# Hybrid decoder layer with 32 experts: token and weight of each slot from a table in memory, two more weight slots doubled, another order of loads

## The chip, the cores and the metric

One core of a Trainium2 chip runs the whole program. The metric is the device time of one execution in microseconds (us), as the median over runs. The engines are TensorE (PE), VectorE (DVE), ScalarE (ACT), GpSimd (POOL) and SyncE (SP), which here only issues transfers.

## What is computed

One decoder layer on 256 tokens of width 1024, all in float32. After an attention part (8 heads with a sliding window, 8 with block-sparse attention, a common output projection) comes a mixture of experts, which takes most of the time:

```python
glog = (h @ w_rg) + b_rg                      # 4 groups, top 1
elog = ((h @ w_re) + b_re)                    # 32 experts, top 2 inside the group
w = gw * jax.nn.softmax(top_v, axis=-1)       # weight of each token's two experts
...
return (jax.nn.silu(xb @ w_g[e]) * (xb @ w_u[e])) @ w_d[e]   # 1024 -> 512 -> 1024, each expert on its tokens
...
x = x + hier_moe(hf, ...)
gate = jax.nn.sigmoid(rms_norm(x, ple_norm[i]) @ w_ple_gate[i])
x = x + gate * rms_norm(p[i] @ w_ple_proj[i], ple_out_norm[i])
```

## The kernel before

**Expert pairs.** The 32 experts are taken as 16 pairs. An expert has 64 slots, so a pair has 128, one a partition. (If an expert had more than 64 tokens, the 16 pairs would run again in further rounds, up to 4; with these inputs one round runs.) A pair's weights are twelve loads of 1 MB, numbered by use: 0 to 3 gate, 4 to 7 up, 8 to 11 down (`expert_slot`). `ring` holds one place for each of the twelve. Loads 4 to 11 (`TWICE`) have a second place, used by odd pairs, in buffers that the attention part has left (`place`). SyncE's queue issues all loads in program order (`pair_loads`): each waits until TensorE has read what stood in its place, in the pair before (single places) or two pairs before (doubled ones), counted by `slots_read`. The order inside a pair is `TWICE_FIRST` (4 to 11, then 0 to 3) up to pair 9, `BETWEEN` (4 to 7, 0 to 3, 8 to 11) for pairs 10 and 11, and `BY_USE` (0 to 11) from pair 12.

**One pair on TensorE** (`pair_step`): first half of gate (L765); the row product of the next pair (L739); two mixes of the pair before (L806); second half of gate; a mix; up; a mix; transposes of the activations (L792); transposes of the next pair's token rows, first half (L748); transposes of the slot weights (L798); the token rows' second half; down (L779). After pair 8 `project_p` (L700) is inserted once. TensorE's queue is in order.

**Which token sits in which slot.** VectorE compares a slot counter with each token's rank in its expert (`select`, L1365), which gives a 0/1 matrix `sel` of tokens by slots. TensorE multiplies it by the token numbers (`row_of_slot`, L739), VectorE turns the result into a row index (`find_rows`, L1472), and GpSimd clears `x_slots` (L459) and gathers the 128 rows from `h_rows` in HBM by an indirect DMA (`rows_by_slot`, L463). VectorE multiplies `sel` by the weights (`weigh`, L1373), TensorE transposes that (L798), ScalarE copies it to `swT` (L1085), and the mixes multiply `swT` by the pair's output and add it to the tokens (L806, L1461). Pair 0 gets its tokens by a product with `sel` (`gather_first`, L708), not by a DMA.

**Ahead of pair 0** stand, in an order written out by hand, attention of two token halves (j = 0, 1), the output projection (L600), the router (`route`, L1385 to L1410, `route_weights` L1416 to L1420) and the ranks. **Behind pair 15** come the last mixes, loads of `w_ple_gate` into ring places 8 to 11, their scaling by GpSimd (L478) and the gate products (L884). Line 567 is the probabilities' transposes (`prob_transposes`), line 431 GpSimd's scaling of the probabilities ahead of them, line 397 a small load on GpSimd's queue, line 362 the stores of the result.

Of the kernel before, what the change touches and what calls it, by code (L numbers as in the profile page):

```python
# [28 lines left out]
P = 128  # L29
# [25 lines left out]
def build_program(nc, t, out):  # L55
# [15 lines left out]
    TWICE = range(4, RING)  # L71
    LEAD_TURNS = 4
# [3 lines left out]
    BETWEEN = (4, 5, 6, 7, 0, 1, 2, 3, 8, 9, 10, 11)  # L76
# [4 lines left out]
    scratch = nc.dram_tensor("bias_scratch", (16, TOEP), F32, kind="Internal")  # L81
    h_rows = nc.dram_tensor("h_rows", (T, D), F32, kind="Internal").ap()
    ctx = ExitStack()
    with ctx:
# [3 lines left out]
        def sem(name):  # L88
# [5 lines left out]
        wo_space = sb("wo_space", [P, 8192])  # L94
        w_out_sb = wo_space[:, :].rearrange("p (k n) -> p k n", k=KD)
# [32 lines left out]
        w_out_place = wo_space[:, 0:2048]  # L128
        swT = wo_space[:, 2048:2304]
        key = wo_space[:, 2304:2560].rearrange("p (j r e) -> p j r e", j=NT, r=ROUNDS_MAX)  # L130
        sel = wo_space[:, 2560:2816].rearrange("p (j e s) -> p j e s", j=NT, e=2)
        selw = wo_space[:, 2816:3072].rearrange("p (j e s) -> p j e s", j=NT, e=2)
        silu = wo_space[:, 3072:3584]
        pT = wo_space[:, 3584:4096].rearrange("p (k t) -> p k t", k=KP)

        act = wo_space[:, 4096:4608]
        actT = wo_space[:, 4608:5120].rearrange("p (m s) -> p m s", m=MF)
        xTe = wo_space[:, 5120:6144].rearrange("p (k s) -> p k s", k=KD)
        y_sb = wo_space[:, 6144:7168]
        p_sb = wo_space[:, 6144:6656].rearrange("p (j c) -> p j c", j=NT)  # L140
        x_slots = wo_space[:, 7168:8192]
# [5 lines left out]
        gB = ring[:, 5, 0:D]  # L147

# [5 lines left out]
        token = sb("token", [P, NT])  # L154
# [27 lines left out]
        weight = sb("weight", [P, NT, ROUNDS_MAX, E])  # L182
# [29 lines left out]
        r_max, r_exp, member_ready, rank_mm, key_ready, n_ready = (sem(n) for n in (  # L212
            "r_max", "r_exp", "member_ready", "rank_mm", "key_ready", "n_ready"))
# [3 lines left out]
        h_out, row_mm, row_ready, rows_clear, rows_asked, rows_in = (sem(n) for n in (  # L217
            "h_out", "row_mm", "row_ready", "rows_clear", "rows_asked", "rows_in"))
# [68 lines left out]
        def _(sp):  # L287
# [41 lines left out]
            def pair_loads(i, pair, odd, slots=TWICE_FIRST):  # L329
                for s in slots:  # L330
                    sp.wait_ge(slots_read, RING * (i - (2 if s in TWICE else 1)) + (s + 1))
                    if s == 8:
                        sp.sem_inc(pair_asked, 1)
# [1239 lines left out]
```

## Time and profile before

| | us |
|---|---|
| median of 3 runs | 616.78 (616.75 to 619.54) |
| profiled execution, its own time | 614.52 |
| span from first to last instruction | 612.6 |
| TensorE busy | 583.7 (95%) |
| VectorE, ScalarE, GpSimd busy | 149.9, 132.1, 86.6 |
| moved from HBM | 229.15 MB |

The profile is of one execution. Times in its views count from the span's start. TensorE's busy time counts instructions in flight, so a busy TensorE is not one at its peak. A weight load of the matmul (PEld) is shown apart from the matmul (PE).

### The profile page before, as it was taken

How to read it: one execution, taken by the hardware profiler on the slowest of the kernel's cores; microseconds unless marked ns; L12 is line 12 of the kernel's file. 1: busy time of each engine (PE TensorE's matmuls, PEld its weight loads, DVE VectorE, ACT ScalarE, POOL GpSimd, SP SyncE). 2: the span in 40 equal slices, each digit the busy share in tenths (PEclk: the TensorE clock that was granted, in tenths of full speed). 3: DMA queues.
4: the chain of work that ended last, by engine and by line, in shares of the span. 5: the costliest groups of instructions: out<-in, count | busy, mean ns of one | idle time of the engine just before them, and what ended most of it. 6: DMA issues, size and time to landing. Idle time of an engine off the chain costs nothing.

```text
span 612.6 us, 7320 instructions
## 1 busy us (share of the span) xinstructions
PE 583.7 (95%) x2498; PEld 239.2 (39%) x2498; DVE 149.9 (24%) x349; ACT 132.1 (22%) x353; POOL 86.6 (14%) x79
## 2 busy tenths in 40 slices
PE   6999989999999999997979799899999999999997
PEld 3454455734333333333333333333433333333445
DVE  1054863521121211121202020111121120211242
ACT  2029456412102020202020203120201202020131
POOL 1223331021011010101010101010101101000510
PEclk9999999999999999999999999999999999999999
DMA  8999947799999999999999999999899999999701
GB/s 344 293 233 347 420 167 285 282 354 423 419 421 421 419 423 420 422 420 422 419 423 420 422 420 420 370 423 421 351 381 424 422 419 421 421 422 419 304 17 52
DMA packets 37615, 225.54 MB, mean 368 GB/s; under 512 B 5513, under 2 KB 8145, under 8 KB 13020
## 3 DMA queue, kind: packets, MB, share of 16 engines
q1 hardware_dynamic: 32416, 218.90, 87.9%
q10 hardware_dynamic: 2812, 4.34, 2.5%
q0 software_dynamic: 2368, 2.06, 1.2%
q8 instruction: 10, 0.16, 0.1%
q14 instruction: 9, 0.07, 0.0%
HBM read 229.15 MB, written 2.12 MB: 378 GB/s over the span
## 4 chain that ended last, share of the span: by engine, by line
PE 75%; DMA 18%; DVE 4%; ACT 1%; issue 1%; POOL 0%; SPq 0%; DVEq 0%; ACTq 0%; POOLq 0%
PE bank L765 29%; DMA ring<-in_w_exp_gate 17%; PE bank L779 14%; PE bank L806 8%; PE bank L508 6%; PE bank L884 5%; PE bank L600 3%; PE bank L748 2%; PE bank L700 1%; PE bank L792 1%; PE bank L739 1%; PE bank L578 1%; DMA ring<-in_w_in 1%; PE bank L567 1%; PE bank L553 1%
## 5 line engine op out<-in xcount | busy, mean ns | idle before, releaser
L765 PE MATMUL bank<-ring,wo_space 128*64 128x512 f32 x768 | 172.9, 596 | 12.7 <-DMA ring<-in_w_exp_gate 9.9
L765 PEld LDWEIGHTS bank<-ring,wo_space 128*64 128x64 f32 x768 | 53.5, 137 | 126.0 <-issue 125.3
L806 PE MATMUL bank<-wo_space 128*128 128x512 f32 x128 | 66.9, 627 | 0.0
L1461 DVE TENSOR_TENSOR xs<-xs,bank 128x512 f32<-128x512 f32 x64 | 43.9, 687 | 80.2 <-PE bank L806 80.2
L779 PE MATMUL bank<-pg_space,wo_space 128*64 128x512 f32 x256 | 56.7, 595 | 0.1
L459 POOL TENSOR_TENSOR wo_space<-zero 128x1024 f32<-128x1024 f32 x15 | 28.2, 1883 | 201.7 <-PE bank L748 194.1
L779 PE MATMUL bank<-ring,wo_space 128*64 128x512 f32 x256 | 56.7, 595 | 0.0
L1079 ACT ACTIVATE wo_space<-bank 128x512 f32<-128x512 f32 x16 | 9.6, 597 | 174.0 <-PE bank L765 174.0
L508 PE MATMUL bank<-ring,xo_space 128*128 128x512 f32 x96 | 45.4, 624 | 0.7 <-DMA ring<-in_w_in 0.7
L1465 DVE COPY wo_space<-bank 128x512 f32<-128x512 f32 x16 | 11.1, 691 | 129.2 <-PE bank L779 129.2
L1081 ACT COPY wo_space<-bank 128x512 f32<-128x512 f32 x16 | 9.4, 586 | 143.8 <-PE bank L792 143.8
L463 POOL DMA_INDIRECT wo_space<-h_rows,token_row x15 | 15.7, 1044 | 166.9 <-DVE token_row L1472 166.9
L1071 ACT ACTIVATE wo_space<-bank,g_ffn 128x128 f32<-128x128 f32 x128 | 37.2, 398 | 2.3 <-PE bank L708 2.3
L1493 DVE TENSOR_TENSOR wo_space<-wo_space,bank 128x512 f32<-128x512 f32 x16 | 11.0, 688 | 106.0 <-PE bank L765 106.0
L806 PEld LDWEIGHTS bank<-wo_space 128*128 128x128 f32 x128 | 20.6, 189 | 34.6 <-issue 34.6
L779 PEld LDWEIGHTS bank<-pg_space,wo_space 128*64 128x64 f32 x256 | 18.0, 137 | 33.1 <-issue 33.1
L779 PEld LDWEIGHTS bank<-ring,wo_space 128*64 128x64 f32 x256 | 17.6, 137 | 33.4 <-issue 33.4
L600 PE MATMUL bank<-wo_space,xo_space 128*128 128x512 f32 x64 | 29.2, 598 | 0.3 <-ACT xo_space L983 0.3
L765 PE MATMUL bank<-wo_space 128*64 128x512 f32 x64 | 29.2, 598 | 0.0
L765 PE MATMUL bank<-xo_space,wo_space 128*64 128x512 f32 x64 | 29.2, 598 | 0.0
L765 PE MATMUL bank<-qh_space,wo_space 128*64 128x512 f32 x64 | 28.8, 592 | 0.0
L765 PE MATMUL bank<-qn_space,wo_space 128*64 128x512 f32 x64 | 28.8, 592 | 0.0
(188 smaller groups left out, 498.9 us busy)
## 6 DMA issues: line engine op xcount, KB each, us to landing
ring<-in_w_exp_gate SPq DMA_DIRECT2D x64, 1024.0 KB, 15.9
ring<-in_w_exp_up SPq DMA_DIRECT2D x32, 1024.0 KB, 18.6
ring<-in_w_exp_down SPq DMA_DIRECT2D x32, 1024.0 KB, 18.6
pg_space<-in_w_exp_down SPq DMA_DIRECT2D x32, 1024.0 KB, 21.2
qn_space<-in_w_exp_up SPq DMA_DIRECT2D x8, 1024.0 KB, 20.9
wo_space<-in_w_exp_up SPq DMA_DIRECT2D x8, 1024.0 KB, 19.0
qh_space<-in_w_exp_up SPq DMA_DIRECT2D x8, 1024.0 KB, 18.6
xo_space<-in_w_exp_up SPq DMA_DIRECT2D x8, 1024.0 KB, 17.0
```

The costliest lines, as they stand in the source:

```text
L459: pool.tensor_tensor(x_slots, zeros, zeros, ALU.mult).then_inc(rows_clear, 1)
L463: pool.indirect_dma_start(x_slots, None, h_rows, bass.IndirectOffsetOnAxis(ap=token_row[:, 0:1], axis=0), bounds_check=T - 1, oob_is_err=F ...
L508: mm = pe.matmul(bank[:, 3 * j + n, :], xT[j][:, k, :], w_in_sb[:, k, n * 512:(n + 1) * 512], start=(k == 0), stop=(k == KD - 1))
L600: mm = pe.matmul(bank[:, PJ_BANKS[j][g][n], :], oT[j][:, g, i, :], w_out_sb[:, 4 * g + i, n * 512:(n + 1) * 512], start=(i == 0), stop=(i ...
L748: mm = pe.transpose(bank[:, b, k * P:(k + 1) * P], x_slots[:, (4 * b + k) * P:(4 * b + k + 1) * P], ident[:, :])
L765: mm = pe.matmul(bank[e * SLOTS:(e + 1) * SLOTS, 2 + part, :], xTe[:, 4 * half + k, e * SLOTS:(e + 1) * SLOTS], w[e][:, k, :], start=(half ...
L779: mm = pe.matmul(bank[e * SLOTS:(e + 1) * SLOTS, 6 + n, :], actT[:, m, e * SLOTS:(e + 1) * SLOTS], w[e][:, m % 2, n * 512:(n + 1) * 512], ...
L806: pe.matmul(bank[:, 4 * j + n, :], swT[:, j * P:(j + 1) * P], y_sb[:, n * 512:(n + 1) * 512], start=True, stop=True).then_inc(mix_mm, 1)
L884: mm = pe.matmul(bank[:, b, 0:width], xfT[:, j, k, :], w_pg[:, k, c0:c0 + width], start=(k == 0), stop=(k == KD - 1))
L1071: actv.mul(xTe[:, 4 * b + k, :], bank[:, b, k * P:(k + 1) * P], g_ffn[:, 4 * b + k:4 * b + k + 1]).then_inc(xte_ready, 1)
L1461: V.tensor_tensor(xn, xn, bank[:, 4 * j + n, :], ALU.add).then_inc(mix_added, 1)
L1465: V.tensor_copy(y_sb[:, 512:1024], bank[:, 7, :]).then_inc(y1_ready, 1)
```

## The change

Token and weight of each slot are no longer made in each pair. VectorE works out, for each token and each of its two experts, the place of that slot in a table of 128 slot rows by 64 columns (16 pairs in 4 rounds), each entry two float32 numbers: token and weight. GpSimd first stores an empty table in HBM, then writes the entries by four indirect DMAs (two token halves, two experts), waits for them, and reads the table into SBUF. In each pair VectorE copies the pair's column to `slot_now`, casts the next pair's tokens to the row index, and builds `swT` by one comparison with a token counter. `row_of_slot`, `weight_transposes` and ScalarE's copy of `swT` go; `silu` and `act` share a place. Loads 2 and 3 are doubled too (a new buffer `spare`, and a second quarter of the output projection's buffer); `TWICE_FIRST` (2 to 11, 0, 1) now ends at pair 5, `BETWEEN` (2, 3, 0, 1, 4 to 11) stands at pairs 6 and 7, `BY_USE` from pair 8. One output projection is moved ahead of a group of transposes in the attention part, the squares of the projected p are taken from SBUF in two steps, and the scratch for GpSimd's DMAs is set to 4096 bytes.

```diff
-    TWICE = range(4, RING)
-    LEAD_TURNS = 4
+    TWICE = range(2, RING)
+    LEAD_TURNS = 2
-    BETWEEN = (4, 5, 6, 7, 0, 1, 2, 3, 8, 9, 10, 11)
+    BETWEEN = (2, 3, 0, 1, 4, 5, 6, 7, 8, 9, 10, 11)
...
-                return (xo_place, w_out_place, qh_place, ht_place)[s - TWICE[0]]
+                return (spare[:, :], wo_places[1], xo_place, wo_places[0], qh_place, ht_place)[s - TWICE[0]]
...
+            sp.dma_start(place(2, True), expert_slot(1, 2)).then_inc(landed(2, True), 16)
             sp.wait_ge(m_ready, 6)
             sp.dma_start(place(8, True), expert_slot(1, 8)).then_inc(landed(8, True), 16)
...
             sp.wait_ge(proj_mm, 6)
-            sp.dma_start(w_out_place, expert_slot(1, 5)).then_inc(landed(5, True), 16)
+            sp.dma_start(place(5, True), expert_slot(1, 5)).then_inc(landed(5, True), 16)
+            sp.dma_start(place(3, True), expert_slot(1, 3)).then_inc(landed(3, True), 16)
             sp.wait_ge(pv_mm, 4)
...
-            def rows_by_slot(i):
+            def entries_to_table(j):
+
+                pool.wait_ge(entry_ready, j + 1)
+                for c in range(2):
+                    pool.indirect_dma_start(slot_table, bass.IndirectOffsetOnAxis(ap=entry_at[:, j, c:c + 1], axis=0),
+                                            entry[:, j, c, :], None,
+                                            bounds_check=P * COLS - 1, oob_is_err=False).then_inc(entries_out, 16)
+
+            def clear_rows(i):
 
                 pool.wait_ge(gather_mm, 2 * i + 2)
                 pool.tensor_tensor(x_slots, zeros, zeros, ALU.mult).then_inc(rows_clear, 1)
+
+            def rows_by_slot(i):
+
                 pool.wait_ge(row_ready, i + 1)
                 pool.wait_ge(rows_clear, i + 1)
                 pool.sem_inc(rows_asked, 1)
                 pool.indirect_dma_start(x_slots, None, h_rows, bass.IndirectOffsetOnAxis(ap=token_row[:, 0:1], axis=0),
                                         bounds_check=T - 1, oob_is_err=False).then_inc(rows_in, 16)
 
+            pool.wait_ge(proj_mm, 8)
+            pool.iota(token_iota, [[1, T]], base=0, channel_multiplier=0,
+                      allow_small_or_imprecise_dtypes=True).then_inc(iota_ready, 1)
+            pool.wait_ge(table_out, 16)
+            entries_to_table(0)
+            entries_to_table(1)
+            pool.wait_ge(entries_out, 64)
+            small(table[:, :, :], table_rows, table_in)
+            clear_rows(0)
             pool.wait_ge(h_out, 32)
             rows_by_slot(0)
+            clear_rows(1)
             rows_by_slot(1)
...
             scores(1, (2,))
+            out_projection(0, 1, 1)
             prob_transposes(1, 1)
-            out_projection(0, 1, 1)
...
                 gate_or_up(odd, turn, i, 0, 0)
-                if has_next:
-                    row_of_slot(i + 1)
...
                 if has_next:
                     slot_transposes(i + 1, 0)
+                if has_next:
+                    slot_transposes(i + 1, 1)
                 if previous is None:
                     pe.wait_ge(pp_out, 1)
-                else:
-                    pe.wait_ge(mix_added, 4 * previous + 8)
-                weight_transposes(i)
-                if has_next:
-                    slot_transposes(i + 1, 1)
...
+            def entry_column(j):
+
+                link(V.scalar_tensor_tensor(out=at[:, :], in0=key[:, j, :], scalar=float(COLS), in1=expert_at[:, :],
+                                            op0=ALU.mult, op1=ALU.add))
+                link(V.tensor_tensor(chosen[:, :, :], ra[:, :, :], at[:, :].unsqueeze(1).to_broadcast([P, 2, E]), ALU.mult))
+                link(V.tensor_reduce(place_of[:, :, 0], chosen[:, :, :], AX, ALU.max))
+
+            def entry_rank(j):
+
+                link(V.tensor_tensor(chosen[:, :, :], ra[:, :, :], key[:, j, :].unsqueeze(1).to_broadcast([P, 2, E]), ALU.mult))
+                link(V.tensor_reduce(place_of[:, :, 1], chosen[:, :, :], AX, ALU.max))
+                link(V.tensor_scalar(place_of[:, :, 2], place_of[:, :, 1], float(SLOTS), None, ALU.is_gt))
+
+            def entry_place(j):
+
+                for r in range(2, ROUNDS_MAX):
+                    link(V.scalar_tensor_tensor(out=place_of[:, :, 2], in0=place_of[:, :, 1], scalar=float(SLOTS * r),
+                                                in1=place_of[:, :, 2], op0=ALU.is_gt, op1=ALU.add))
+                link(V.scalar_tensor_tensor(out=place_of[:, :, 0], in0=place_of[:, :, 2],
+                                            scalar=float(PAIRS - SLOTS * COLS), in1=place_of[:, :, 0],
+                                            op0=ALU.mult, op1=ALU.add))
+                V.tensor_copy(entry_at[:, j, :], place_of[:, :, 0]).then_inc(entry_ready, 1)
...
-                link(V.tensor_tensor(r[:, 2:3], r[:, 1:2], r[:, 9:10], ALU.mult))
-                link(V.tensor_scalar(rb[:, :], ra[:, 1, :], r[:, 2:3], None, ALU.mult))
-                link(V.scalar_tensor_tensor(out=weight[:, j, 0, :], in0=ra[:, 0, :], scalar=r[:, 1:2], in1=rb[:, :],
-                                            op0=ALU.mult, op1=ALU.add))
+                link(V.reciprocal(entry[:, j, 0, 1:2], r[:, 0:1]))
+                V.tensor_tensor(entry[:, j, 1, 1:2], entry[:, j, 0, 1:2], r[:, 9:10], ALU.mult)
...
             route_weights(1)
+            entry_column(1)
+            entry_rank(1)
+            entry_place(1)
...
-                V.tensor_scalar(token_row[:, :], bank[:, 3, 0:1], float(2 * T), None, ALU.add).then_inc(row_ready, 1)
+                V.tensor_copy(token_row[:, :], table[:, bass.ds(i, 1), 0]).then_inc(row_ready, 1)
+
+            def weigh():
+
+                V.tensor_scalar(swT, token_iota, slot_now[:, 0:1], slot_now[:, 1:2],
+                                ALU.is_equal, ALU.mult).then_inc(swt_ready, 1)
...
-                weigh(i)
+                V.tensor_copy(slot_now[:, :], table[:, bass.ds(i, 1), :].rearrange("p c q -> p (c q)")).then_inc(slot_ready, 1)
...
+            dve.wait_ge(iota_ready, 1)
+            dve.wait_ge(table_in, 16)
             pair_step(None, True)
             pair_step(0, True)
```

## Rows read from the trace of the kernel before

**Rows 1.** The page: span, and GB/s moved in 40 equal slices of it.

```profile
span 612.6 us, 7320 instructions
...
GB/s 344 293 233 347 420 167 285 282 354 423 419 421 421 419 423 420 422 420 422 419 423 420 422 420 420 370 423 421 351 381 424 422 419 421 421 422 419 304 17 52
```

**Rows 2.** The chain that ended last, in order: start us, us, what.

```profile
317.33 3.67 PE bank L765 x16
...
466.91 3.43 PE bank L765 x16
470.34 0.54 PE bank L739 x4
470.88 1.82 PE bank L806 x4
...
486.42 0.22 PE bank L798 x2
...
494.10 3.43 PE bank L765 x16
...
551.90 1.91 PE bank L806 x4
...
574.95 3.63 PE bank L806 x8
```

**Rows 3.** Timeline, first matmuls of pairs 8 and 9: start, us, [idle before].

```profile
347.85 3.65 PE L765 MATMUL bank<-ring,wo_space 128*64 128x512 f32 x16 [3.12 <-DMA ring<-in_w_exp_gate]
...
385.13 3.65 PE L765 MATMUL bank<-ring,wo_space 128*64 128x512 f32 x16 [2.81 <-ACT wo_space L1098]
```

**Rows 4.** Loads of L334, issue and landing: end of pair 2, of 15, all.

```profile
L334 SPq DMA_DIRECT2D ring<-in_w_exp_gate x1: 333/333/333, 156.8 to 156.8; - x1
...
DMA to landing us min/median/max: 12.8/12.8/12.8
...
L334 SPq DMA_DIRECT2D pg_space<-in_w_exp_down x1: 2012/2012/2012, 540.8 to 540.8; - x1
...
DMA to landing us min/median/max: 28.0/28.0/28.0
...
DMA to landing us min/median/max: 4.8/19.3/28.0
```

**Rows 5.** Sums of one stretch: busy of each engine, granted clock, DMA share, GB/s.

```profile
170.00:390.00 220.00, 207.31 (x912) 76.22 (x909) 37.03 (x67) 33.86 (x97) 20.40 (x14) 1.00 1.01 419
```

**Rows 6.** Timeline around pair 0.

```profile
120.49 0.25 DVE L1420 SCALAR_TENSOR_TENSOR weight<-ra,rs,rb 128x32 f32<-128x32 f32 x1
...
126.14 0.61 PE L739 MATMUL bank<-token,wo_space 128*128 128x1 f32 x4 [0.79 <-DVE wo_space L1365]
...
127.91 1.19 POOL L463 DMA_INDIRECT wo_space<-h_rows,token_row  x1 [3.48 <-DVE token_row L1472]
...
137.34 0.69 DVE L1493 TENSOR_TENSOR wo_space<-wo_space,bank 128x512 f32<-128x512 f32 x1 [10.40 <-PE bank L765]
...
138.66 0.60 PE L748 MATMUL bank<-ident,wo_space 128*128 128x128 f32 x4
```

**Rows 7.** Issue to landing: small loads L397, row gathers L463, final stores L362.

```profile
DMA to landing us min/median/max: 5.7/6.1/6.6
...
DMA to landing us min/median/max: 6.3/7.9/8.5
...
DMA to landing us min/median/max: 1.9/2.0/2.2
```

**Rows 8.** Timeline of the attention part where the projection is moved.

```profile
81.75 1.10 PE L567 MATMUL bank<-ident,pg_space 128*128 128x128 f32 x8 [1.91 <-POOL pg_space L431]
...
82.68 3.60 PE L600 MATMUL bank<-wo_space,xo_space 128*128 128x512 f32 x8
```

**Rows 9.** Timeline, TensorE's first 512-column matmuls, and those a little later.

```profile
6.83 5.26 PE L508 MATMUL bank<-ring,xo_space 128*128 128x512 f32 x6 [0.72 <-DMA ring<-in_w_in]
...
14.28 5.42 PE L508 MATMUL bank<-ring,xo_space 128*128 128x512 f32 x12
```

More of the change, by code:

```diff
@@ L180, in build_program @@
         member = sb("member", [P, NT, E])
-        weight = sb("weight", [P, NT, ROUNDS_MAX, E])
+        table = sb("table", [P, COLS, 2])
+        entry = sb("entry", [P, NT, 2, 2])
+        entry_at = sb("entry_at", [P, NT, 2], U32)
+        expert_at = sb("expert_at", [P, E])
+        at = sb("at", [P, E])
+        chosen = sb("chosen", [P, 2, E])
+        place_of = sb("place_of", [P, 2, 3])
+        slot_now = sb("slot_now", [P, 2])
         counts = sb("counts", [P, 4])
@@ L329, in pair_loads @@
             def pair_loads(i, pair, odd, slots=TWICE_FIRST):
-                for s in slots:
+                for n, s in enumerate(slots):
                     sp.wait_ge(slots_read, RING * (i - (2 if s in TWICE else 1)) + (s + 1))
-                    if s == 8:
+                    if n == 0 or s // 4 != slots[n - 1] // 4:
                         sp.sem_inc(pair_asked, 1)
@@ L407, in _ @@
             small(r_bias[:, G:G + E], row("b_router_expert"), route_in)
+            table_rows = slot_table.rearrange("(p c) q -> p c q", c=COLS)
+            pool.memset(table[:, :, 0], float(2 * T)).then_inc(table_clear, 1)
+            pool.memset(table[:, :, 1], 0.0).then_inc(table_clear, 1)
+            pool.wait_ge(table_clear, 2)
+            small(table_rows, table[:, :, :], table_out)
             def rsqrt_heads(n, j, h0, h1):
@@ L733, in _ @@
             gather_first(1, 1)
-            def row_of_slot(i):
-                pe.wait_ge(sel_ready, i + 1)
-                for j in range(NT):
-                    mm = pe.matmul(bank[:, 3, 0:1], sel[:, j, :, :].rearrange("p e s -> p (e s)"), token[:, j:j + 1],
-                                   start=(j == 0), stop=(j == NT - 1))
-                mm.then_inc(row_mm, 1)
             def slot_transposes(i, b):
@@ L1113, in _ @@
                 projected_p(n)
+            for j in range(NT):
+                p_squares(j)
+            actv.wait_ge(pp_squared, NT)
             with actv.Fori(2 * PLE_TURN, before_last) as previous:
@@ L1348, in _ @@
             x_stats(0)
-            keys = key.rearrange("p j r e -> p j (r e)")
-            weights = weight[:, :, :, :].rearrange("p j r e -> p j (r e)")
             def select_first(j, s):
@@ L1449, in _ @@
             V.tensor_copy(n_i[:, :], rs[:, 0, 1:5]).then_inc(n_ready, 1)
-            for r in range(1, ROUNDS_MAX):
-                V.tensor_copy(weight[:, :, r, :], weight[:, :, 0, :]).then_inc(key_ready, 1)
-                V.tensor_scalar(key[:, :, r, :], key[:, :, 0, :], -float(SLOTS * r), None,
-                                ALU.add).then_inc(key_ready, 1)
-            dve.wait_ge(key_ready, 2 * (ROUNDS_MAX - 1))
             def add_mix(i, nth, j, n):
```

122 lines of the change are left out of this document (51 added, 71 removed).

## The prediction

> **What bounds the kernel now.** I read the page first, then the chain that ended last, then landings of single loads, then the timeline around the first pair. The page's GB/s row [rows 1] shows two programs: up to slice 8 (about 125 us) the transfers have holes, and from slice 9 to slice 36 they sit near 420 GB/s. The reader should see in the chain [rows 2] that the expert stage has two paces. From pair 7 to pair 8 a pair takes 347.85 - 317.33 = 30.5 us [rows 2, 3], and TensorE's row at 347.85 begins after a 3.12 us wait for a gate load [rows 3]: transfers pace it. One window of this stretch moves 419 GB/s [rows 5], so 1 MB takes 2.5 us, twelve loads 30.0 us, and the rest of the 30.5 is the row gather. From pair 9 on a pair takes 494.10 - 466.91 = 27.2 us [rows 2]: TensorE's own pace. The stream of loads has hardly any slack against this: the last load of pair 2 is issued at 156.8 and lands 12.8 later, at 169.6; the last one of pair 15 is issued at 540.8 and lands at 568.8 [rows 4]. Between them lie 13 pairs, 13 x 30.5 = 396.5 us, and the stretch is 399.2, so the stream stood still for only 2.7 us. TensorE ends its last down product at 574.95 [rows 2], 6.2 us after that load; half a down product (a pair's loads 10 and 11; as many matmuls as half of gate, which takes 3.43 [rows 2], 3.5 with its start) is the least that can follow it. So both resources are nearly full, and the transfers are the floor: no saving on an engine counts unless the stream of loads starts earlier or stands still less.
>
> **The parts.**
>
> *Products taken out of each pair.* The token product costs 0.54, and the two mixes behind it 1.82 [rows 2]; in the last pair, which has none, the mixes take 1.91. That is 0.45 saved, and the weight transposes are 0.22. New own pace of TensorE: 27.2 - 0.7 = 26.5 us. ScalarE loses one copy; VectorE trades two 128x256 products for one and a few tiny copies; neither paces a pair. By itself this moves nothing at the end, since a load stream of 30.5 us a pair covers it.
>
> *Two more slots doubled.* Loads 2 and 3 of pair 1 leave the queue behind pair 0's first reads and go into holes of the attention stage [rows 1]. Two loads fewer in the full stretch: -5.0 us for the stream, if nothing else delays it. Load 3 is put behind load 5 in SyncE's queue, ahead of load 11, the first store of h_rows, load 6 and p; each may land up to 2.5 us later. Work on the path is hidden from that by at least the router of the second half; without cover it would cost 2.5 us, and I take 0.
>
> *Order of use from pair 8.* Today the order stays "doubled first" up to pair 9. In that order TensorE starts a pair only when its last load has landed. Switched at pair 6, TensorE runs at its own pace from pair 5: 11 x 26.5 + 9 for the PLE projection (today pair 9 starts 37.3 after pair 8 [rows 3], 10.1 more than a pair, and four squares of ScalarE leave that stretch) = 300.5 us. Pair 5 starts three pairs after pair 2 is complete; worked out below that is 261.6, so its own pace would end at 562, before the stream does. TensorE then trails the loads, and the end is the last landing + 3.5 us. The switch itself opens one hole: load 0 of pair 6 now stands third in its pair's order, 7.5 us after pair 5 is complete; it may go only when pair 5's first gate half is read (3.5 us [rows 2]) and needs 4.8 us to land (the shortest [rows 4]). That is 0.9 us of hole, in place of the 2.7 of today.
>
> *Swap of a projection in the attention stage.* The transposes at 81.75 waited 1.91 us for GpSimd [rows 8]; the projection of 3.60 behind them can run in that wait. The saving is bounded by 0 and 1.91. The next transposes of this kind wait for exponentials that now start later behind ScalarE's copies; I take 0.5. The new small VectorE steps for the first half of the table give back 0.2. Net -0.3 at the start of pair 0.
>
> *The table: a new chain ahead of pair 1.* This is the part that costs. Today the token row of pair 1 is ready at once: the token product is at 126.14, the gather is issued at 127.91, and the transposes of its rows run at 138.66 without a wait [rows 6]. Now the entries must be written to HBM, read back as a table, and only then can the gather be asked for. VectorE's weights end with the row at 120.49 [rows 6], two steps of which go; ten small steps of 0.25 follow: 120.2 + 2.5 - 0.3 = 122.4. GpSimd answers 1.0 later and issues two scatters 1.1 apart (its gather's own 1.19 [rows 6]), the second at 124.4. No scatter stands in the trace. From below: stores with the queue empty land in 2.0 us; from above: GpSimd's own small loads took 5.7 to 6.6 with the queue full [rows 7]. Here the queue is part full, so I take 5.0: 129.4. Reading the table: 0.4 to wake, 6.1 to land (same row, queue full): 135.9. VectorE's copy and cast 0.5, GpSimd 1.0: the gather is issued at 137.4 and lands 7.9 later [rows 7], at 145.3. What is queued behind: VectorE's own wait for the table holds back only the product at 137.34 (its input is ready 1.3 us earlier now), a cost of little; TensorE's row transposes hold back down of pair 0; and loads 8 to 11 of pair 2 wait for that down, the queue of SyncE behind them.
>
> The Trainium skill (DMA: Bandwidth & Descriptors, Anatomy of one DMA) gives about 2.0 us of fixed cost a DMA on this path, mostly the receipt of the write, the heaviest at HBM. By it the scatter would be in at 126.4, the table at 129.0, the gathered rows at 138.4; the rows of this trace with a full queue are three times as long.
>
> *The clock.* TensorE would stand for about 8 us before those transposes. In the stretch of 170 to 390 its clock stayed at 1.00 (2.4 GHz) [rows 5] across waits of 3.12. At the program's start, after idling, six 512-column matmuls took 5.26 us, and a little later twelve took 5.42 [rows 9]: half rate for at least 5.3 us. Bounds: 0, and 7.0 if all of down (twice 3.5 us) ran at half rate. An 8 us wait is nearer to the start of the program than to 3.12, so I take a loss of half of 5.3: 2.6 us. The Trainium skill (TensorE: Matmul & The Clock Gate, HAM oscillation) tells of the same fall, to 1.2 GHz, behind a wait for a DMA; no row here shows it in mid-kernel.
>
> *Sum.* Rows in 145.3; two groups of transposes 0.9; half of down 3.5; clock 2.6: 152.3. Load 8 of pair 2 lands 4.8 later, 157.1; five more loads 12.5 and a gather 0.5: pair 2 is complete at 170.1, against 169.6 today. So the stall eats all of the two doubled slots, +0.5. Then 396.5 + 0.9: the last load at 567.5; + 3.5: down ends at 571.0 against 574.95, -3.95 us. Behind it nothing changes: four loads of w_ple_gate take 10 us after the last expert load, and TensorE has 3.5 + 3.6 us of down and mixes [rows 2] and then half of the gate chunks to do before it wants the last one. The profiled execution took 614.52 (span 612.6); it becomes 610.6. The median of the runs shown, 616.78, is 2.3 above it; forecast 612.8 us, -0.64%.
>
> **The rivals.**
>
> 1. *Short table (0.20).* The chain is in by 141, and down of pair 0 is not late for the stream. For it: part of the time the queue is not full, and an empty queue shows 2.0 us [rows 7]. Against: three transfers in a row, the last of them beside full loads. Pair 2 is complete at 164.6, the last load at 562.0, down ends at 565.5: -9.4, 607.4 us. This is where the rule of that DMA page leads.
> 2. *Long table: slower (0.15).* Each step takes what the longest gather took, 8.5 us [rows 7]: 124.4 + 8.5 + 0.4 + 8.5 + 1.5 + 8.5 = 151.8, and all of down at half rate, 7.0 for 2.6. The end moves by 6.5 + 4.4 from my sum: +7.0, 623.7 us. It decides once the rows land after 149.3 with my clock cost (no gain), and is slower by 0.5% from 152.4.
> 3. *The stream stands still as often as before (0.20).* TensorE's pair stays near 27.2, so that pair 5's reads come late at the switch, or the order opens other holes: 2.7 instead of 0.9 us, and some of TensorE's own pace shows. -2, 614.8 us.
> 4. *The saved products count for nothing.* That is in the sum already: TensorE waits instead. It would show as waits for loads in pairs 14 and 15.
>
> **How the numbers follow.** The forecast has 0.45. A difference under 0.5% (3.1 us) is about what a measurement of this kernel can tell from none. Faster by more: rival 1 (0.20) and 0.34 of the forecast's 0.45 (rows in by 146.1), 0.54; within: the other 0.11 and rival 3, 0.31; slower: 0.15. The range runs from rival 1 (607.4) to a table with rows in at about 151 (+1.7: 618.5); what is left out is most of rival 2 and a still shorter start. The forecast's own range, with rows in from 143 to 148, is 610.5 to 615.5.
>
> **What the profile after would show.** The first gather issued about 137 and landed about 145, TensorE idle some 8 us before the row transposes of pair 1, matmuls of down in pair 0 at twice their time; pair 2 complete near 170; a hole of about 1 us at load 0 of pair 6; pairs at 26.5 us between 262 and 480, then waits for loads in pairs 14 and 15; the last expert load at 567.5, down's end 3.5 us later. The prediction is wrong if the table lands before 132 or after 140, if TensorE still sets the pace at the end (down's end more than 5 us behind the last load), or if a gather in a later pair comes after its transposes want it.

## The result, and the profile after

The kernel before took 616.76 us (median of 4 runs, 615.66 to 619.54), the changed kernel 609.28 (4 runs, 608.57 to 609.69): ratio 0.987, 95% interval 0.9844 to 0.9895. The forecast was 612.8, a gain of 4.0 us; measured were 7.5. The sign and the range held; the forecast gain is little more than half of the measured one.

The profiled execution took 608.94 us (span 607.2); that of before took 614.52 (span 612.6). Between the two profiled executions lie only 5.6 us (5.4 of span), so about 2 of the 7.5 us don't come from anything that these two show.

The page of the changed kernel, against [rows 1]: span, granted clock in tenths and GB/s by 40 slices (15.2 us each; slices are counted from 0 here).

```profile
span 607.2 us, 7093 instructions
...
PEclk9999999997999999999999999999999999999999
...
GB/s 341 306 242 351 421 233 309 327 317 336 417 423 419 421 422 419 422 345 424 421 423 419 421 422 419 414 420 420 420 421 420 422 421 420 421 421 421 335 17 52
```

The full rate now begins at slice 10, not 9, and is broken in slice 17 (258 to 273 us). Slice 9 (137 to 152 us) has a fallen clock. The two holes of before, in slices 25 and 28, 29, are gone.

What TensorE waited for from 118 us on: engine and place, what it waited for, us in total, times, longest.

```profile
PE bank L780 <- DMA wo_space<-h_rows,token_row: 5.3, 1, 5.3
PE bank L797 <- DMA ring<-in_w_exp_gate: 3.9, 3, 1.3
PE bank L797 <- DMA ring<-in_w_exp_up: 1.7, 2, 1.3
PE bank L797 <- ACT low_space L1111: 1.6, 1, 1.6
PE bank L797 <- DMA qn_space<-in_w_exp_up: 1.6, 2, 1.1
```

One new wait of 5.3 us, for the rows of pair 1; the 3.1 us waits of [rows 3] are gone; the wait behind the projection is 1.6 instead of 2.81. The stretch in order, TensorE and then GpSimd (start us, us, what, [idle before, and what ended it]), against [rows 6]:

```profile
117.53 0.66 PE L670 MATMUL bank<-ident,wo_space 128*128 128x128 f32 x4 [1.34 <-DMA wo_space<-in_p]
...
119.02 3.24 PE L748 MATMUL bank<-wo_space,xo_space 128*128 128x128 f32 x16 [0.24 <-DVE wo_space L1374]
122.19 14.36 PE L797 MATMUL bank<-ring,wo_space 128*64 128x512 f32 x64
...
143.48 1.97 PE L780 MATMUL bank<-ident,wo_space 128*128 128x128 f32 x8 [5.29 <-DMA wo_space<-h_rows,token_row]
```

```profile
122.38 0.97 POOL L478 DMA_INDIRECT slot_table<-entry,entry_at  x1 [5.80 <-DVE entry_at L1403]
123.66 0.97 POOL L478 DMA_INDIRECT slot_table<-entry,entry_at  x1 [0.30 <-issue]
129.62 0.59 POOL L410 DMA_DIRECT2D table<-slot_table  x1 [4.99 <-DMA slot_table<-entry,entry_at]
...
135.39 1.08 POOL L492 DMA_INDIRECT wo_space<-h_rows,token_row  x1 [3.26 <-DVE token_row L1493]
```

The second scatter landed at 129.3, the table at 134.2 (4.6 after its issue), the rows at 143.4 (8.0 after theirs). The clock in two stretches of it: start and end, length, busy of each engine, granted clock, DMA share, GB/s.

```profile
134.00:140.00 6.00, 3.29 (x16) 1.11 (x12) 1.24 (x4) 0.58 (x1) 1.08 (x1) 1.00 1.00 418
140.00:147.00 7.00, 3.52 (x12) 2.10 (x14) 0.00 (x0) 2.17 (x8) 1.46 (x1) 0.51 1.02 421
```

TensorE stood from 138.2 on, and its clock was at half rate (1.2 of 2.4 GHz) from 140 to 147: two groups of transposes took 1.97 instead of 0.9, and the down product of pair 0 0.8 more than the others (7.85 for 7.09). The last issues and the chain's end, against [rows 4] and [rows 2]: first the loads of pair 15, issue to landing, then the chain.

```profile
L345 SPq DMA_DIRECT2D pg_space<-in_w_exp_down x2: 2004/2007/2010, 536.1 to 538.2; - x2
...
DMA to landing us min/median/max: 27.2/27.3/27.5
```

```profile
428.59 3.43 PE bank L797 x16
...
455.07 3.43 PE bank L797 x16
...
538.24 27.50 DMA pg_space<-in_w_exp_down
565.88 3.65 PE bank L811 x16
569.53 3.63 PE bank L831 x8
```

A pair takes 455.07 - 428.59 = 26.5 us; the chain at the end runs through landings, not through TensorE alone as in [rows 2]; down ends 3.8 us behind the last expert load, which lands at 565.7.

### The profile page after: what moved, and what is told of

Same layout as the page of the kernel before. It is cut to its first block, busy times and chain, and to the rows that moved or that the text cites. A ratio compares the mean times of both kernels' runs of the same rounds, so it can differ in the third digit from the quotient of the medians.

```text
span 607.2 us, 7093 instructions
## 1 busy us (share of the span) xinstructions
PE 576.4 (95%) x2406; PEld 238.8 (39%) x2406; DVE 143.6 (24%) x359; ACT 128.1 (21%) x333; POOL 92.6 (15%) x89
## 4 chain that ended last, share of the span: by engine, by line
PE 73%; DMA 23%; DVE 2%; issue 1%; ACT 1%; POOL 1%; SPq 0%; POOLq 0%; DVEq 0%; ACTq 0%
PE bank L797 26%; PE bank L811 15%; DMA pg_space<-in_w_exp_down 9%; PE bank L831 8%; PE bank L548 6%; PE bank L640 5%; PE bank L902 5%; DMA ring<-in_w_exp_down 4%; DMA ring<-in_w_exp_gate 4%; PE bank L780 2%; DMA wo_space<-h_rows,token_row 1%; PE bank L740 1%; DMA wo_space<-in_p 1%; DMA slot_table<-entry,entry_at 1%; PE bank L607 1%
## 5 line engine op out<-in xcount | busy, mean ns | idle before, releaser
L797 PE MATMUL bank<-ring,wo_space 128*64 128x512 f32 x640 | 144.3, 596 | 7.3 <-DMA ring<-in_w_exp_gate 3.9
L797 PEld LDWEIGHTS bank<-ring,wo_space 128*64 128x64 f32 x640 | 47.4, 137 | 99.7 <-issue 99.1
L797 PE MATMUL bank<-wo_space 128*64 128x512 f32 x128 | 58.4, 599 | 0.0
L811 PE MATMUL bank<-ring,wo_space 128*64 128x512 f32 x256 | 57.7, 601 | 0.3 <-DMA ring<-in_w_exp_down 0.3
L1089 ACT ACTIVATE wo_space<-bank,g_ffn 128x128 f32<-128x128 f32 x128 | 34.9, 390 | 8.2 <-PE bank L780 5.8
L811 PEld LDWEIGHTS bank<-pg_space,wo_space 128*64 128x64 f32 x256 | 20.5, 137 | 32.4 <-issue 32.4
L811 PEld LDWEIGHTS bank<-ring,wo_space 128*64 128x64 f32 x256 | 20.4, 139 | 32.2 <-issue 32.2
L797 PE MATMUL bank<-spare,wo_space 128*64 128x512 f32 x64 | 29.2, 598 | 0.0
```

The costliest lines, as they stand in the source:

```text
L797: mm = pe.matmul(bank[e * SLOTS:(e + 1) * SLOTS, 2 + part, :], xTe[:, 4 * half + k, e * SLOTS:(e + 1) * SLOTS], w[e][:, k, :], start=(half ...
L811: mm = pe.matmul(bank[e * SLOTS:(e + 1) * SLOTS, 6 + n, :], actT[:, m, e * SLOTS:(e + 1) * SLOTS], w[e][:, m % 2, n * 512:(n + 1) * 512], ...
L1089: actv.mul(xTe[:, 4 * b + k, :], bank[:, b, k * P:(k + 1) * P], g_ffn[:, 4 * b + k:4 * b + k + 1]).then_inc(xte_ready, 1)
```

## The experiments

Fifteen runs of thirteen kernels, each timed against the kernel before on the same chip but for the third of before, which is one execution. The runs stand on four chips; executions of before with a high clock have medians of 614.5 to 615.0 us on them. Where a time is given without a run's name beside it, it is that run's median. The kernel before itself spreads over 7 us from execution to execution; that spread is a part of the answer.

**Before, once more.** 

> The kernel before, unchanged, profiled once more: the profiled execution shown before the prediction took 614.5 us, its timed runs 616.8. Theory A (the profiled execution was a lucky one: TensorE's waits of 3.1 us for loads at pairs 6 to 8 sometimes drop its clock, and in the kernel before TensorE paces the end, so this shows): span near 614.8 and granted clock below 1.00 for the profiled execution or for the timed ones. Theory B (the 2.3 us lie outside the span, in the launch): span again 612.6 with a time near 616.8.

615.89 us (614.16 to 620.06), ratio 0.9986 (0.9954 to 1.0018). On the four chips the kernel before was executed 77 times with its clock on record: in the 36 executions with a mean granted clock of 0.994 or more it took 614.0 to 615.5 us (median 614.8), in the 41 with 0.986 to 0.992 it took 616.3 to 621.6 (618.1). None of the 77 lies between. The changed kernel has a clock of 0.989 to 0.994 in its eight executions, and takes 606.5 to 609.9. So the time of before goes with its mean clock, and the profile that I reckoned from, at clock 1.00, is of the quick class. It isn't enough that the clock falls somewhere: the profile of this run (614.96 us, clock 0.997) has it at half rate from about 80 to 84 us, in the attention part, and is as quick as those without a fall. (Of the four first timed executions of before, whose clocks aren't on record, one took 615.66, between the classes.)

**The order of use alone.** The kernel before with one number changed:

```
-    LEAD_TURNS = 4
+    LEAD_TURNS = 2
```

> The kernel before with the order of loads alone switched at pair 6 instead of pair 10 (pairs 2 to 5 doubled first, 6 and 7 between, by use from 8). Stream theory (the end is the last expert load plus 3.5 us, unless TensorE's own pace is later): TensorE runs at its own 27.2 us from pair 5 on, its own end is 256.3 + 11 x 27.2 + 10.1 = 565.6 and the stream's 566 to 568 + 3.5, so 3 to 5 us faster than before, 612 to 614. Rival (the order only decides who waits, not the end; the gain of the change is the work taken off TensorE): no change, 616.8.

610.19 us (609.87 to 612.17), ratio 0.9896 (0.9839 to 0.9952); again, with more executions:

> The kernel before with its order of use from pair 8 and nothing else, once more with more executions: 610.2 again within 0.7 us, few of them with a clock under 0.992, and 0.7 to 1.5 us above the changed kernel.

610.07 (608.88 to 611.61), ratio 0.9885 (0.985 to 0.9919). The ten executions have a median of 610.15, the eight of the changed kernel 609.0. Both are quicker than the 612 to 614 that I expected at first. One number gives 6 of the 7.5 us; by these medians the table, the doubled slots and the swap together give 1.1, which is no firm number, since the runs were on other chips and the intervals against before overlap. Compared within the quick class, the order alone gives 4.8 us: 614.8 to 610.05, the median of its eight executions at 0.994 or more. A fallen clock costs this kernel 1.6 to 2.1 us: its two executions at 0.990 and 0.993 took 611.6 and 612.2.

**The old order in the changed kernel** (LEAD_TURNS back to 4).

> The changed kernel with the switch of order put back to pair 10 (doubled first up to pair 9). Stream theory: TensorE is held at 30.5 us a pair up to pair 9, the switch opens a hole of 5 to 6 us in the stream at load 0 of pair 10, and the end moves by 4 to 5 us: 613 to 614.5. Rival (TensorE's saved 0.7 us a pair makes the gain): no change, 609.3.

615.76 us (613.27 to 618.22), ratio 0.9976 (0.9942 to 1.0009). Slower than the 613 to 614.5 expected, by 1.3 us at the least. TensorE's timeline in pairs 6 and 8, and sums of two stretches:

```profile
290.62 6.43 PE L797 MATMUL bank<-ring,wo_space 128*64 128x512 f32 x16 [3.79 <-DMA ring<-in_w_exp_gate]
...
351.62 6.65 PE L797 MATMUL bank<-ring,wo_space 128*64 128x512 f32 x16 [3.79 <-DMA ring<-in_w_exp_gate]
```

```profile
282.00:297.00 15.00, 11.21 (x41) 3.56 (x37) 0.89 (x3) 0.59 (x1) 1.03 (x1) 0.77 1.02 420
...
388.00:394.00 6.00, 4.35 (x18) 1.56 (x18) 0.00 (x0) 3.37 (x6) 0.00 (x0) 1.00 0.01 3
```

A TensorE that is quicker in its pair waits 3.8 us for slots 0 and 1, where that of before waited 3.1; behind it the clock falls, and half a gate takes 6.43 us for 3.65. It happens again in pair 8, 6.65 for 3.65. The expected hole at the switch of order is there, and is nearly twice as long as the 5 to 6 us expected: load 0 of pair 10 lands at 398.5, 12.2 us behind the load ahead of it instead of 2.5, so the hole is 9.7 us; the last row has 3 GB/s. It waits for TensorE's read in pair 9, which the 3.0 us lost in pair 8 delay; that they are the whole difference isn't shown. The last load lands at 573.6, 7.8 us behind that of the changed kernel.

**The table without the two doubled slots** (TWICE back to slots 4 to 11, the order of pairs 6 and 7 as before, order of use from pair 8 kept).

> The changed kernel with loads 2 and 3 not doubled again (loads 4 to 11 doubled, order between as before: 4 to 7, 0 to 3, 8 to 11, still from pair 6). The table and the saved products stay. Stream theory: the stall ahead of pair 1 still costs the stream its 5 us, and now two loads more stand in the full stretch: 5 us slower than the changed kernel, 614, less about 1 us for the hole at load 0 of pair 6, which goes. Rival (saved products make the gain): 609 to 610.

613.11 us (611.62 to 614.63), ratio 0.9934 (0.9904 to 0.9965). As expected: 3 us above order alone, 4 above the changed kernel. The table, with the swap and the products that it saves, costs 3 (the profile has a wait of 7.5 us for pair 1's rows), and the two doubled slots give back 4.

**The swap alone.**

```
-            prob_transposes(1, 1)
             out_projection(0, 1, 1)
+            prob_transposes(1, 1)
```

> The kernel before with one edit of the change alone: the output projection ahead of the second transposes of the probabilities. The next transposes and pair 0 start 0.5 us earlier; TensorE or the loads then wait for the same stream, so the median stays within 0.5 us of before.

616.37 us (612.69 to 619.58), ratio 0.9994 (0.9959 to 1.0029). By the median nothing; but its four executions with a clock of 0.997 or more took 612.7 to 614.3, mean 613.4, against 614.8 for before. Pair 0's first matmul is at 120.12, against 121.69 to 122.45 in five profiles without the swap: 1.6 to 2.3 us, not 0.5. Its profile also caught what profiles of before had not, an execution of the class with the lower clock (617.65 us, clock 0.989):

```profile
375.42 7.13 PE L700 MATMUL bank<-low_space,wo_space 128*128 128x512 f32 x16
385.46 6.63 PE L765 MATMUL bank<-ring,wo_space 128*64 128x512 f32 x16 [2.91 <-ACT wo_space L1098]
```

```profile
285.00:290.00 5.00, 4.59 (x14) 1.79 (x16) 0.00 (x0) 0.00 (x0) 0.00 (x0) 0.66 1.01 419
347.00:351.00 4.00, 4.00 (x14) 1.38 (x11) 0.00 (x0) 0.00 (x0) 0.00 (x0) 0.57 1.02 424
...
383.00:392.00 9.00, 6.54 (x16) 1.90 (x16) 0.00 (x0) 1.83 (x6) 0.00 (x0) 0.62 0.52 218
...
571.16 7.09 PE bank L779 x32
```

TensorE waits 2.91 us for ScalarE's squares behind the PLE projection. [rows 3] has the same wait, 2.81, and half a gate of 3.65 behind it; here the clock is at half rate and it takes 6.63. The loads stood still too, 3.5 us, for the slot that this gate was reading. Since TensorE's own pace sets the end of the kernel before, nothing gives the 3 us back: down ends at 578.25, against 574.95 in [rows 2]. The first two rows of sums are two more falls, shorter ones, behind waits of 3.1 us for slots 0 and 1 in pairs 6 and 8. The loads went on there (419 and 424 GB/s) and set the pace, so these two cost the end nothing that the profile shows. What costs this execution its 3 us is the one fall that lies where TensorE sets the pace and not the loads.

**Before, a third time, one execution.** 

> The kernel before once more, for a profile of an execution whose clock is 0.986 to 0.992. If such an execution has the clock fallen at one of TensorE's 3.1 us waits for slots 0 and 1 in pairs 6 to 8, its last down product ends later by what the slow stretch took, 2 to 6 us; if the profile is one at 0.997 or more, its span is 612.4 to 613.6 and it settles nothing.

614.62 us at clock 1.00, span 612.9: by the last sentence of the expectation it settles nothing. Neither its gate behind the projection nor its waits in pairs 6 to 8 show a fall.

**The changed kernel, once more.** 

> The changed kernel once more, beside the three variants of it. If the loads pace its end, its times agree within 1 us of 609.3 and its spans don't follow its granted clock; if TensorE paced it, as in the kernel before, the executions with a clock under 0.992 would be 2 to 6 us longer than those above it.

608.60 us (606.48 to 609.91), ratio 0.9888 (0.9859 to 0.9918). Its executions at 0.991 to 0.992 took 608.1 to 609.9 and that at 0.994 took 606.5, which is outside the 1 us expected. The profile is of the quick one: the read of the table is issued at 125.17 (129.62 above), the rows' transposes start at 140.06 for 143.48, and the last load lands at 563.3 for 565.7. So its 2.5 us less of span are those of the loads, behind a table chain that was 3.4 us quicker; a dependence on the clock itself isn't shown.

**p ahead of load 3.** In the queue of SyncE load 3 of pair 1 goes behind the transfer of p.

> The changed kernel with load 3 of pair 1 issued behind the transfer of p, not ahead of it. If that load is what made p late: p lands near 115.5 instead of 117.5, TensorE's wait of 1.3 us for it goes, with it the fall of the granted clock at 119.6, the first gate starts near 121.3 instead of 122.2, and all behind it comes 0.6 to 1.3 us earlier, so 608.0 to 608.7. The rival, that p is late for another reason or that load 3 itself is then late for pair 1: nothing within 0.3 us, or slower by what load 3 costs.

609.02 us (607.26 to 609.86), ratio 0.9881 (0.9849 to 0.9913): nothing, where 608.0 to 608.7 was expected. p landed 3.9 us after its issue instead of 6.6, TensorE didn't wait for it, and that gain was eaten by the next wait:

```profile
118.56 2.05 PE L748 MATMUL bank<-wo_space,xo_space 128*128 128x128 f32 x16 [0.24 <-DVE wo_space L1374]
120.54 3.65 PE L797 MATMUL bank<-ring,wo_space 128*64 128x512 f32 x16
...
PE bank L780 <- DMA wo_space<-h_rows,token_row: 7.4, 1, 7.4
```

```profile
112.00:119.00 7.00, 6.76 (x47) 6.65 (x45) 4.15 (x24) 3.82 (x8) 3.00 (x4) 0.76 0.89 292
138.00:149.00 11.00, 5.21 (x18) 2.62 (x20) 0.00 (x0) 2.17 (x8) 1.89 (x1) 0.54 0.94 388
```

Pair 0 starts 1.65 us earlier; and then TensorE waits 7.4 us instead of 5.3 for the same rows. The fall of the clock at 119.6 is gone, but there is one ahead of it in its place (0.76 from 112 to 119), and behind the longer wait the clock stays down until about 149, not 147. The gather was issued at 135.83, against 135.39: an earlier TensorE doesn't bring the table's chain forward.

**Pair 1's rows without the table.** The token row of pair 1 comes from a product, as before; the table is read behind that gather.

```
+            V.tensor_tensor(sel1, iota..., key[:, :, 2:4]..., ALU.is_equal)
...
+                for j in range(NT):
+                    mm = pe.matmul(bank[:, 5, 0:1], sel1[:, j, :, :]..., token[:, j:j + 1], ...)
...
             clear_rows(0)
             rows_by_slot(0)
+            pool.wait_ge(entries_out, 64)
+            small(table[:, :, :], table_rows, table_in)
```

> The changed kernel, but the token row of pair 1 comes from a product, as in the kernel before, so that its gather doesn't wait for the table; the table is read behind that gather and serves the weights and all later pairs. If TensorE's wait of 5.3 us for the rows of pair 1, and the fall of the clock behind it, is what the table costs: the rows land near 135, the wait is under 1 us, down of pair 0 starts near 138.5 instead of 145.4, pair 2's last load is issued some 5 us earlier, and the end with it: 604 to 605.5. The rival, that the end is set by the stream of loads, which doesn't depend on that stall since its buffers are free in another order: within 1 us of 609.3.

608.47 us (607.55 to 608.79), ratio 0.9875 (0.9847 to 0.9903): 0.1 below the changed kernel on the same chip (608.60), where I expected 4 to 5; the rival that I wrote down, within 1 us of 609.3, is what came. The stall did go. Where its gain went is in TensorE's timeline:

```profile
136.65 1.04 PE L794 MATMUL bank<-ident,wo_space 128*128 128x128 f32 x8
137.62 7.09 PE L825 MATMUL bank<-ring,wo_space 128*64 128x512 f32 x32
...
227.35 3.65 PE L811 MATMUL bank<-ring,wo_space 128*64 128x512 f32 x16 [3.13 <-DMA ring<-in_w_exp_gate]
...
257.81 4.53 PE L811 MATMUL bank<-ring,wo_space 128*64 128x512 f32 x10 [3.75 <-DMA ring<-in_w_exp_gate]
```

```profile
258.00:260.00 2.00, 2.00 (x6) 0.62 (x6) 0.00 (x0) 0.00 (x0) 0.00 (x0) 0.50 0.71 291
260.00:262.00 2.00, 2.00 (x6) 0.53 (x4) 0.00 (x0) 0.00 (x0) 0.00 (x0) 0.50 0.33 133
262.00:264.00 2.00, 2.00 (x9) 0.50 (x5) 0.00 (x0) 0.00 (x0) 0.00 (x0) 0.76 0.05 18
```

Rows' transposes at 136.65 without a wait, seven us earlier. A TensorE that early meets the loads in pair 4, waits 3.1 and then 3.8 us, and the clock falls while it reads slots 0 and 1 of pair 5. Load 0 of pair 6, which needs that slot, goes out at 264.0, as late as in the changed kernel (264.2), though the last load of pair 5 landed 2.7 us earlier (257.7 for 260.4), and the loads stand still for 3.0 us instead of 1.2: 18 GB/s in the last row. With p ahead of load 3 as well:

> Both edits, the product for pair 1's rows and load 3 behind p. If the two are independent, the gains add: 603 to 605, 0.6 to 1.3 us below the product alone.

608.27 us (607.40 to 609.28), ratio 0.9871 (0.9843 to 0.9899). The same as the product alone, where 603 to 605 was expected.

**Four doubled slots ahead of slots 0 and 1 in the pairs between.**

```
-    BETWEEN = (2, 3, 0, 1, 4, 5, 6, 7, 8, 9, 10, 11)
+    BETWEEN = (2, 3, 4, 5, 0, 1, 6, 7, 8, 9, 10, 11)
```

> The product for pair 1's rows, and pairs 6 and 7 take four doubled slots ahead of slots 0 and 1 (2, 3, 4, 5, 0, 1, 6 ...) instead of two. In the product's own run load 1 of pair 5 landed at 257.7, TensorE had waited 3.7 us for it, its clock fell to half from 256 to 262, slots 0 and 1 were read slowly, load 0 of pair 6 went out at 264.02 and the stream of loads stood still for 3.0 us; what the product had won was given back there. If that is so, two loads more ahead of load 0 (5.0 us of the stream) close the hole even at half clock: the last load lands 3.0 us earlier, near 562.4, and the median falls from 608.5 to 605 to 606. The rival, that TensorE's waits in pairs 4 and 5 set the end by themselves: 608 to 609.

606.93 us (606.81 to 607.52), ratio 0.9844 (0.9806 to 0.9882). About half of what I expected: 1.5 us less than the product's kernel. The hole in pair 6 is closed, load 0 lands 2.5 us behind the load ahead of it; the waits and the fall of the clock ahead of it are still there, and TensorE, late by them, opens a hole of 2.7 us at load 0 of pair 8. In the changed kernel, the same edit:

> The changed kernel with that order of pairs 6 and 7 alone. Its hole at load 0 of pair 6 is 1.0 to 1.2 us wide; if it closes, 1 us less than the changed kernel, 607.6 to 608.5. The rival, that loads 0 and 1 come too late for pair 6: TensorE waits at its start, no gain or a loss of 1 to 2 us.

609.11 us (606.97 to 610.49), ratio 0.9866 (0.9827 to 0.9905): no gain that can be told. Its hole in pair 6 is gone too, but in this profile the rows of pair 1 came 1.5 us later than in the first (wait of 7.5 us) and that hides it.

**The order one turn earlier, on both.**

```
-    LEAD_TURNS = 2
+    LEAD_TURNS = 1
```

> The product for pair 1's rows, four doubled slots first in the two pairs between, and these pairs one turn earlier: pairs 4 and 5 between, order of use from pair 6. In the run with pairs 6 and 7 between, TensorE waited 3.2 us near 225 and 3.8 us near 254 for slots 0 and 1, its clock fell for 6 us, and the loads stood still for 2.7 us at load 0 of pair 8. If those waits are what is left, they are gone with slots 0 and 1 loaded earlier: no fall of the clock between 200 and 270, no hole over 1 us behind pair 3, last load landed near 561.5 to 562.5, median 605 to 606. The rival, that TensorE is late for load 0 of pair 6 as it is for pair 8 now: the hole moves to 255 to 265 and the time stays at 606.5 to 607.5.

604.68 us (604.26 to 606.01), ratio 0.9805 (0.9772 to 0.9838), a little better than expected: the quickest of all, 12 us below before and over 4 below the changed kernel. From its sums by stretch and its page:

```profile
150.00:200.00 50.00, 50.00 (x226) 18.70 (x222) 8.09 (x17) 7.68 (x22) 5.84 (x4) 1.00 1.01 420
200.00:270.00 70.00, 70.00 (x306) 26.02 (x306) 13.07 (x24) 9.74 (x28) 6.36 (x5) 1.00 1.00 414
```

```profile
GB/s 341 311 231 337 422 266 314 328 307 421 420 418 423 419 422 421 386 424 420 422 420 423 419 423 418 422 419 421 421 421 420 422 420 422 421 419 420 308 18 52
```

TensorE is busy without a gap from 150 to 270 at full clock, its longest wait for a load is 1.3 us, and the last load lands at 561.1. And the same turn in the changed kernel, whose TensorE is late:

> The changed kernel with its order of use one turn earlier, from pair 6, and nothing else. Its TensorE is 3 to 5 us later than with the product, by the stall for the rows of pair 1. By the rule that a load of slot 0 waits for the read of that slot one pair before: TensorE starts pair 5 near 259 to 260, load 0 of pair 6 goes out 3.8 us later and lands 4.9 us after that, near 268.5, where the stream could have had it at 263: a hole of 3 to 5 us, 610.5 to 613. The rival, that an earlier order of use only takes waits away: 608 to 609.

616.40 us (613.79 to 618.96), ratio 0.9996 (0.9972 to 1.002). The sign is as expected, the size double (610.5 to 613 expected), since the hole opens in pair 4, the first of the two pairs between, where I had looked at pair 6. TensorE, the load, and the sums:

```profile
199.62 7.09 PE L811 MATMUL bank<-ring,wo_space 128*64 128x512 f32 x32
206.52 3.63 PE L797 MATMUL bank<-ring,wo_space 128*64 128x512 f32 x16
210.07 1.98 PE L831 MATMUL bank<-wo_space 128*128 128x512 f32 x4
```

```profile
L345 SPq DMA_DIRECT2D ring<-in_w_exp_gate x1: 328/328/328, 210.1 to 210.1; - x1
...
DMA to landing us min/median/max: 5.1/5.1/5.1
```

```profile
204.00:208.00 4.00, 4.00 (x22) 1.62 (x20) 0.92 (x3) 0.58 (x1) 0.00 (x0) 1.00 0.00 0
```

Load 0 of pair 4 is issued as TensorE ends the first gate half of pair 3, at 210.1, when loads had stopped landing at 204.6: no byte moves for 4 us, 8.2 us of hole in all. In the quickest kernel the same gate half ends 9.7 us earlier and there is no hole:

```profile
196.96 3.43 PE bank L811 x16
```

But the two kernels differ in more than TensorE's lateness: the quickest puts four doubled loads ahead of slot 0, this one two. Two loads are 5.0 us of the stream, so by an estimate four would have left this kernel a hole of 3.2 us; neither that kernel nor the quickest with two loads ahead was run.

## Why the prediction was off

*What bounds the kernel.* Right for the profile that I had: loads are the floor, and gain comes where they stand still less. In the profiles the last load lands the earlier the better the time: 568.8 before, 567.1 and 566.4 with the order alone, 565.7 and 563.3 in the changed kernel, 561.1 in the best. From that landing to the end of the execution it is 43.2 to 43.5 us in each of these but before, where it is 45.7: there TensorE was 2.5 us behind the loads.

*From the profiled time to the median* is the step that failed most. I took the 2.3 us between 614.52 and 616.78 for a constant and subtracted the same gain from both. It is no constant: 41 of 77 executions of before have a lower mean clock and are 1.5 to 7 us above 614.8. The changed kernel keeps its end on the loads, with TensorE trailing, and has no such class. That is 7.5 - 5.6 = 1.9 of the 3.5 us that I missed. The profile said it half: I argued about the clock behind the new wait, and took the clock behind the waits of before as safe because one window showed 1.00. The one profile that caught an execution with the lower clock, of before with the swap, has the costly fall behind the 2.9 us wait for ScalarE after the projection, and two that cost nothing behind the 3.1 us waits of pairs 6 and 8. That all 41 have the costly one there isn't shown.

*The table chain* was priced too high at one link and nearly rightly at the others; with the hole behind it, it is the other part of the miss. Entries were ready at 121.6 (forecast 122.4), the second scatter landed after 5.7 us (5.0), the table after 4.6 (6.1), the gather after 8.0 (7.9). Rows at 143.4, not 145.3. Seven profiles with this chain have the start of the rows' transposes at 140.1 to 145.0; five lie within the forecast's own bounds of 143 to 148, and two, at 140.1 and 141.9, ahead of them. The Trainium skill's fixed cost of about 2 us (DMA: Bandwidth & Descriptors, Anatomy of one DMA) stands against scatters of 1 KB each that took 3.9 and 5.7 us here, and a table read of 64 KB that took 4.6; the trace doesn't agree with it beside the running loads (243 GB/s moved during these scatters, 433 during the read).

*The clock behind the wait*: it fell, for 7 us, and cost (1.97 - 0.9) + 0.8 = 1.9 us, not 2.6: only the transposes and the first matmuls of down lay in it. The Trainium skill (TensorE: Matmul & The Clock Gate, HAM oscillation) tells of a wait for a DMA that drops the clock; the trace agrees for this wait. The 5.3 us of half rate that I took from the start of the program were read from durations alone; the granted clock in the same trace reads 1.00 there, so these rows didn't carry that size. TensorE stood for 5.3 us, not 8.

*The rest* is 1.7 us, from 610.6 to 608.94. Load 8 of pair 2 landed at 154.75, not 157.1, but the five loads and the gather behind it took 14.4 us, not 13.0, so pair 2 was complete at 169.2 against 170.1: 0.9. From there to the last load it took 396.5 us, not 397.4: 0.9 more. Down's end 3.8 us behind it, for 3.5, takes 0.3 back, and 0.2 lie outside the span.

*Swap and start of pair 0.* Forecast -0.3, in this profile +0.5: two misses of opposite sign. The swap alone gives 1.6 to 2.3, near the bound of 1.91 that I had and didn't take. Load 3 ahead of p, which I called hidden, made p land at 117.5; TensorE waited 1.3 us, its clock fell, and `gather_first` took 3.24 for 2.05. The second profile of the same kernel waited only 0.3 us for p and started pair 0 at 119.80, so this cost isn't in every execution. Neither reached the end, as the run with p ahead shows.

*Order of use.* Pairs at 26.5 us, a hole at load 0 of pair 6 (1.16 us, forecast 0.9), waits for loads in pairs 14 and 15 (and one of 1.3 us in pair 5), down's end 3.8 us behind the last load (3.5): near the forecast. But I gave the order and the table one sum and never priced the order by itself, and it is nearly the whole gain. Its terms were there: 1.8 us less hole and 2.7 us less behind the last load are 4.5 us, and the quick executions gave 4.8.

*The rivals.* The short table (607.4) was the nearest in time, but in the first profile the rows came at 143.4, not by 141. In the second they came at 140.0, with pair 2 complete at 167.2 and the last load at 563.3 (164.6 and 562.0 in that rival), and the execution took 606.5: so it does occur, in some executions. Its sum leaves out what an early TensorE meets later: with the product for pair 1's rows pair 2 was complete at 166.4, and the hole of 3.0 us in pair 6 took most of it. The long table and the stream that stands still as often as before did not occur. Nor did, in the first profile, any of the signs that I had named for being wrong (the table was in at 134.2); they looked at the table and the end of the loads and not at the spread of before.

What stays open: why the clock falls in some executions behind waits of 2.9 and 3.1 us and not in others with the same waits, where the 41 executions of before have it, and how much the table, the doubled slots and the swap add on one chip beside the order alone.

## What to carry to other kernels

With some buffers single and some doubled, the order in which loads are asked for has to fit how early or late the consumer is when it gets there: one turn earlier won 2.3 us with a TensorE on time and four doubled loads ahead of the single ones, and lost 7 us with a TensorE 9.7 us later and two of them ahead. Before pricing a change against a profile, look whether the executions fall into classes by granted clock, and ask which class each kernel would have. A stall that is taken away can be worth next to nothing (0.1 us for a wait of 5.3 here) until the next place where the consumer and the loads meet has been moved as well.

## What the runs showed of the hardware

The granted clock of TensorE went to half (0.5, 1.2 GHz) in the middle of a kernel with the loads at full rate. In the expert stage of the 17 profiles it did so behind each of twelve waits of TensorE of 3.75 to 7.5 us. Of twenty waits of 2.7 to 3.2 us there, three were followed by a fall, all in one profile (the swap alone); the twelve in three profiles of before were not. A gate half of 16 matmuls took 6.4 to 6.7 us in it for 3.65. The four scatters of 128 rows of 8 bytes took 6.2, 7.2, 3.9 and 5.7 us to land in one profile, and the same chain of two scatters, a small read and a gather ended 5 us apart in different executions (140.1 to 145.0).
